# Latent tiles of an output projection moved beside the first expert tile's gathers, and diagonal products on sixteen 32x32 array tiles

**Profiler page.** One profiled execution on the slowest core, in us unless ns is written; L12 is line 12 of the kernel. 1 busy time (PEld: TensorE's weight loads), 2 busy tenths in 40 slices (PEclk: granted clock), 3 DMA queues, 4 the chain that ended last, 5 costly groups with the idle time before them and its releaser, 6 DMA issues. The chain is left out here.

```text
span 4082.0 us, 45601 instructions
## 1 busy us (share of the span) xinstructions
PE 2787.6 (68%) x15856; PEld 1167.7 (29%) x15856; DVE 2599.0 (64%) x5943; ACT 1269.3 (31%) x4042; POOL 1511.4 (37%) x1284
## 2 busy tenths in 40 slices
PE   2998966766566656666678875886776666666554
PEld 0565433322222222223222322633332222222111
DVE  1155268876676676677856654647887667666444
ACT  1122033332322322323335632623333222222222
POOL 0000034444444444444444442004444444444443
PEclk7998978878887888888899997987977787878777
DMA  8215099999999999999999997319999999999998
GB/s 336 76 70 214 21 393 421 411 412 421 421 420 420 420 412 417 419 421 411 419 420 391 419 421 317 119 74 414 418 413 410 421 419 411 419 421 418 421 421 341
DMA packets 220743, 1475.90 MB, mean 362 GB/s; under 512 B 28928, under 2 KB 31232, under 8 KB 54624
## 3 DMA queue, kind: packets, MB, share of 16 engines
q0 software_dynamic: 184320, 1342.26, 79.5%
q1 hardware_dynamic: 36192, 130.73, 8.4%
HBM read 1470.70 MB, written 2.20 MB: 361 GB/s over the span
## 5 line engine op out<-in xcount | busy, mean ns | idle before, releaser
L1027 POOL DMA_INDIRECT peer_UV<-in_peer_uv,peer_experts x1280 | 1511.2, 1181 | 2538.4 <-PE peer_psY L1520 1625.3
L1520 PE MATMUL peer_psY<-peer_UV,peer_diag 64*64 64x512 f32 x10240 | 1657.1, 770 | 1101.7 <-ACT peer_diag L1085 1065.7
L1379 DVE CUSTOM_DVE_ANT_0 peer_UV<-peer_UV,peer_h 128x1024 f32<-128x1024 f32 x1280 | 1563.8, 1224 | 969.2 <-DMA peer_UV<-in_peer_uv,peer_experts 966.6
L1520 PEld LDWEIGHTS peer_psY<-peer_UV,peer_diag 64*64 64x64 f32 x10240 | 384.9, 158 | 2177.1 <-ACT peer_diag L1085 1714.9
L1067 ACT ACTIVATE peer_act_out<-peer_dots 128x2 f32<-128x2 f32 x640 | 130.4, 204 | 2008.0 <-DVE peer_dots L1379 2007.6
L1085 ACT ACTIVATE peer_diag<-all_fold,peer_wgt 128x64 f32<-128x64 f32 x1280 | 375.4, 340 | 20.9
L1075 ACT ACTIVATE peer_wgt<-peer_act_out,peer_gate 128x1 f32<-128x1 f32 x1280 | 307.1, 286 | 21.5
L1434 PEld LDWEIGHTS peer_psq<-peer_hT,early_space 128*128 128x128 f32 x1536 | 190.0, 205 | 67.9 <-issue 56.8
L1434 PE MATMUL peer_psq<-peer_hT,early_space 128*128 128x128 f32 x1536 | 199.1, 291 | 10.2 <-DMA early_space<-in_peer_wq 8.4
L1434 PEld LDWEIGHTS peer_psq<-peer_hT,peer_wq 128*128 128x128 f32 x1024 | 129.1, 208 | 51.7 <-issue 39.9
L1434 PE MATMUL peer_psq<-peer_hT,peer_wq 128*128 128x128 f32 x1024 | 135.1, 295 | 12.0 <-DMA peer_wq<-in_peer_wq 10.7
(11 more groups left out here) (231 smaller groups left out, 2384.8 us busy)
## 6 DMA issues: line engine op xcount, KB each, us to landing
mod_W<-in_mod_wT SPq DMA_DIRECT2D x12, 2048.0 KB, 23.6
ab_WB<-in_mod_wT SPq DMA_DIRECT2D x48, 512.0 KB, 5.5
peer_UV<-in_peer_uv,peer_experts POOLq DMA_INDIRECT x1280, 11.1
peer_EW<-in_rg_w_inT SPq DMA_DIRECT2D x20, 512.0 KB, 7.8
early_space<-in_rg_w_inT SPq DMA_DIRECT2D x20, 512.0 KB, 3.5
early_space<-in_peer_wq SPq DMA_DIRECT2D x1, 7168.0 KB, 25.0
peer_wq<-in_peer_wq SPq DMA_DIRECT2D x1, 7168.0 KB, 25.1
ab_WA<-in_ab_w_in SPq DMA_DIRECT2D x1, 4096.0 KB, 17.7
```

The source lines that it names most:

```text
L1027: pool.indirect_dma_start(UV[:, g % RING, :], None, uv_tab, bass.IndirectOffsetOnAxis(ap=experts[:, j % 2, s : s + 1], axis=0)).then_inc(u ...
L1379: nc.vector.tensor_tensor_reduce(UV[:, r, 0:D], UV[:, r, 0:D], h[:, j % 2, :], 1.0, 0.0, ALU.mult, ALU.add, dots[:, g % DOTS : g % DOTS + ...
L1520: ins = nc.tensor.matmul(psY[held, i, :], diag[rows, g % DIAGS, :], UV[rows, g % RING, D + PART * c : D + PART * c + PART], start=(hd == 0 ...
```

**Starting point.**

| what | before |
|---|---|
| time, median of 3 | 4086.68 us |
| the profiled execution's own time | 4083.75 us |
| its span | 4082.0 us, 45601 instructions |
| busy share of the span | PE 68%, PEld 29%, DVE 64%, ACT 31%, POOL 37% |
| indirect gathers (q0) | 1342.26 MB, 79.5% of the 16 engines' span |
| direct transfers (q1) | 130.73 MB, 8.4% |
| instruction fetch (q8 and q14) | 2.05 MB and 0.87 MB |
| HBM over the span | 361 GB/s |
| mean granted TensorE clock | 0.841 |

**Computes.**

```python
# layer 0, mixer: gMLP beside attention, one output projection for both
y = jnp.concatenate([chunk_gmlp(za, ...), block_attention(q, k_all, v_all)], axis=-1) @ w_out
x = x + g1 * y

# each layer: PEER, 128 tokens at a time, 8 heads x 16 experts for each token
q = (tb @ wq).reshape(TOKEN_BLOCK, PEER_HEADS, 2, D_KEY // 2)
s = jnp.einsum('thsd,hskd->thsk', q, keys)
v_half, i_half = lax.top_k(s, PEER_TOPK)
cand = v_half[:, :, 0, :, None] + v_half[:, :, 1, None, :]
top_s, pos = lax.top_k(cand.reshape(..., PEER_TOPK * PEER_TOPK), PEER_TOPK)
gate = jax.nn.softmax(top_s)
ue = jnp.take(u_tab, eidx, axis=0)
ve = jnp.take(v_tab, eidx, axis=0)
act = jax.nn.gelu(jnp.einsum('td,ted->te', tb, ue)) * gate
y = jnp.einsum('te,ted->td', act, ve)
x = x + g2 * y
```

**Modification.**

`TILE` goes from 64 to 32. With it, a slot's product is sixteen matmuls of 32 partitions, 32 columns of weights and 256 moving columns, in place of four of 64, 64 and 512. The output projection keeps its two context tiles in the mixer; its four latent tiles (64 matmuls of 128x128x512) are issued at two matmuls for every three slots of PEER's tile 0 in layer 0, and VectorE adds each finished group to X there. Tile 1 can be normalised and its heads chosen only after that, so four heads are chosen in the second half of tile 0 and four in the first half of tile 1. The projection's weights lie where the query weights of heads 4 to 7 go, so those are loaded during tile 0. The query weights are laid out by head on the host and loaded and awaited by head, in both layers.

```diff
-TILE = 64
+TILE = 32
 D = 1024
 NTILE = P // TILE
 PART = D // NTILE
...
 # the mixer of layer 0
-                for n in range(2 * NT):
+                for n in range(2 * CT):
                     t, h = n // 2, n % 2
...
                         ins = nc.tensor.matmul(
-                            out, src[:, t * P : (t + 1) * P], WA[:, k, 512 * h : 512 * h + 512],
+                            out, src[:, t * P : (t + 1) * P], early.Wo[h][:, k, :],
                             start=(k == 0), stop=(k == DC - 1),
                         )
...
 # PEER: which head is chosen beside which
+            if j == 0:
+                found = [((0, hd + 1), 0)] if hd + 1 < HEADS else []
+                return found + ([((1, hd - 4), 6)] if hd >= 4 else [])
+            return [((1, hd + 4), 0), ((2, hd), 6)] if hd < 4 else [((2, hd), 4)]
...
+        LEAD_AT, LEAD_CALLS = 1, 2 * LT * DC
+        def lead_calls(g):
+            return [c for c in range(LEAD_CALLS) if LEAD_AT + 2 * c // 3 == g]
...
 # SyncE
-                sp.dma_start(wq[:, :, 2 * KEYS :], w[:, :, 2 * KEYS :]).then_inc(wq1_in, 16)
-                sp.dma_start(g2[:], mod_dram[s0, layer, 5].partition_broadcast(P)).then_inc(g2_in, 16)
+                if early is None:
+                    load_queries(range(1, HEADS))
+                    sp.dma_start(g2[:], mod_dram[s0, layer, 5].partition_broadcast(P)).then_inc(g2_in, 16)
+                else:
+                    sp.dma_start(g2[:], mod_dram[s1, layer, 2].partition_broadcast(P)).then_inc(lg_in, 16)
+                    load_queries(range(1, HEADS // 2))
+                    early.load(sp, io, mod_dram, ecol_in)
+                    for n in range(2):
+                        sp.wait_ge(ly_ready, LT * (n + 1))
+                        load_queries(range(HEADS // 2 + 2 * n, HEADS // 2 + 2 * n + 2))
+                    sp.wait_ge(ly_done, 2 * LT)
+                    sp.dma_start(g2[:], mod_dram[s0, layer, 5].partition_broadcast(P)).then_inc(g2_in, 16)
...
 # VectorE, after each finished group of the latent projection
+                            dve.wait_ge(ly_ready, n + 1)
+                            st.then(nc.vector.tensor_tensor(psL[n % 2], psL[n % 2], g2[...], ALU.mult))
+                            nc.vector.tensor_tensor(x, x, psL[n % 2], ALU.add).then_inc(ly_done, 1)
...
 # VectorE, add_tile: one operation for each of the NTILE x NTILE pieces
                                 nc.vector.tensor_tensor(
-                                    tmp[rows, cols], psY[held, i, :], g2[held, cols], ALU.mult
+                                    tmp[rows, cols], psY[held, i, 0:PART], g2[held, cols], ALU.mult
                                 )
...
 # TensorE, beside tile 0 of layer 0
+                def lead_pe(g):
+                    for c in lead_calls(g):
+                        n, k = c // DC, c % DC
+                        half, t = n // LT, n % LT
+                        src = early.uT[:, k, :] if k < GROUPS else early.yA[k - GROUPS]
+                        ins = nc.tensor.matmul(
+                            psL[n % 2], src[:, t * P : (t + 1) * P], early.Wo[half][:, k, :],
+                            start=(k == 0), stop=(k == DC - 1),
+                        )
...
 # TensorE, a slot's product
                             for c in range(NTILE):
                                 held = slice(TILE * c, TILE * c + TILE)
                                 for i in range(NTILE):
                                     rows = slice(TILE * i, TILE * i + TILE)
                                     ins = nc.tensor.matmul(
-                                        psY[held, i, :], diag[rows, g % DIAGS, :],
+                                        psY[held, i, 0:PART], diag[rows, g % DIAGS, :],
                                         UV[rows, g % RING, D + PART * c : D + PART * c + PART],
```

More of the change, by code:

```diff
@@ L749, in _ @@
                 pe.wait_ge(o_done, len(units))
-                pe.wait_ge(wout_in, 16)
+                pe.wait_ge(wout_in, 32)
                 pe.wait_ge(p_ready, len(units))
-                for n in range(2 * NT):
+                for n in range(2 * CT):
                     t, h = n // 2, n % 2
@@ L779, in __init__ @@
         self.space = m.sb("space", [P, 2 * KEYS * HEADS * (DC + 1)])
+        self.h, self.hTn, self.EW = m.sb("h", [P, 2, D]), m.sb("hTn", [P, 2, DC, P]), m.sb("EW", [P, 2, DC, P])
+        half = 2 * KEYS * HEADS * DC // 4
+        self.Wo = [
+            self.space[:, (2 + h) * half : (3 + h) * half].rearrange("p (k n) -> p k n", k=DC) for h in range(2)
+        ]
+        self.uT = self.EW[:].rearrange("p b c t -> p (b c t)").rearrange("p (g t) -> p g t", g=GROUPS)
+        second = [self.h[:, 1, :], self.hTn[:, 1, :, :].rearrange("p c t -> p (c t)")]
+        self.yA = [second[j // 2][:, j % 2 * SEQ : (j % 2 + 1) * SEQ] for j in range(NQ)]
         n = 0
@@ L857, in peer_stage, with choices_in @@
     NSLOT = M * SLOTS
[L860 to L865, removed]
+    FIRST = 1 if early is None else 2
+    def choices_in(j, hd):
+        if early is not None and j < FIRST:
+            if j == 0:
+                found = [((0, hd + 1), 0)] if hd + 1 < HEADS else []
+                return found + ([((1, hd - 4), 6)] if hd >= 4 else [])
+            return [((1, hd + 4), 0), ((2, hd), 6)] if hd < 4 else [((2, hd), 4)]
+        if j == 0:
+            found = [((0, hd + 1), 0)] if hd + 1 < HEADS else []
+            return found + [((1, hd), 6)]
+        if early is not None and j == M - 2:
+            return [((j + 1, i), at) for i, at in ((2 * hd - 1, 0), (2 * hd, 6)) if 0 <= i < HEADS]
+        return [((j + 1, hd), 4)] if j + 1 < M else []
+    order = [(0, 0)] + [jh for j in range(M) for hd in range(HEADS) for jh, _ in choices_in(j, hd)]
     turn_of = {jh: c for c, jh in enumerate(order)}
@@ L896, in peer_stage @@
         UV = m.sb("UV", [P, RING, 2 * D])
-        h = m.sb("h", [P, 2, D])
-        hT = m.sb("hT", [P, 2, DC, P])
+        h = early.h if early is not None else m.sb("h", [P, 2, D])
+        hT = early.hTn if early is not None else m.sb("hT", [P, 2, DC, P])
         qT = m.sb("qT", [P, 2, 2, P])
@@ L916, in peer_stage @@
         psS = m.ps("psS", [P, 2, 2, KEYS])
-        psY = m.ps("psY", [P, NTILE, PART])
-        wq0_in, wq1_in, keys_in = (m.sem(x) for x in ("wq0_in", "wq1_in", "keys_in"))
+        psY = m.ps("psY", [P, NTILE, 512])
+        wq_in = [m.sem(f"wq_in{hd}") for hd in range(HEADS)]
+        keys_in = m.sem("keys_in")
         mod2_in, g2_in, g2b_in = m.sem("mod2_in"), m.sem("g2_in"), m.sem("g2b_in")
@@ L926, in peer_stage @@
         )
-        exp0_done, exp_done, gate0_ready, gate_ready = (
-            m.sem(x) for x in ("exp0_done", "exp_done", "gate0_ready", "gate_ready")
-        )
+        exp_done, gate_ready = m.sem("exp_done"), m.sem("gate_ready")
+        exp1_done, gate1_ready = ([m.sem(f"{x}{j}") for j in range(FIRST)] for x in ("exp1_done", "gate1_ready"))
         uv_in = [m.sem(f"uv_in{r}") for r in range(RING)]
@@ L935, in peer_stage @@
         fin_sq, fin_std, fin_done, stored = (m.sem(x) for x in ("fin_sq", "fin_std", "fin_done", "stored"))
[L938 to L945, removed]
         E0 = (M - 2) * SLOTS
@@ L949, in peer_stage, with lead_ends @@
         NWORK = M * HEADS
+        LEAD_AT, LEAD_CALLS = 1, 2 * LT * DC
+        def lead_calls(g):
+            return [c for c in range(LEAD_CALLS) if LEAD_AT + 2 * c // 3 == g]
+        def lead_ends(n):
+            return LEAD_AT + 2 * (DC * n + DC - 1) // 3
+        LEAD_END = lead_ends(2 * LT - 1) + 4
+        psL = [psT[:, 512 * b : 512 * b + 512] for b in range(2)]
         def early_block(s):
@@ L962, in early_ends @@
             return BLOCK_AT + DC * (n + 1) if n < RB else BLOCK_AT + DC * RB + DC // 2 * (n - RB + 1)
[L964 to L969, removed]
+        psA = [p[:].rearrange("p a b k -> p (a b k)") for p in (psq, psS)]
+        early_gates = [psT[:, CTX * a : CTX * (a + 1)] for a in range(4)]
         def early_unit(u):
@@ L1033, in _, with square, root @@
                 st = Steps(act, act_step)
[L1034 to L1038, removed]
+                def square(t, junk):
+                    nc.scalar.activation(junk, X[:, T0 + t, :], ACT.Square, accum_out=ss[:, t : t + 1]).then_inc(sq_done, 1)
+                def root(a, b):
                     act.wait_ge(sq_done, b)
@@ L1042, in _ @@
                     ).then_inc(std_ready, 1)
+                for a, b in ((0, 1), (1, M if early is None else 2)):
+                    for t in range(a, b):
+                        square(t, UV[:, t % RING, 0:D])
+                    root(a, b)
                 def copy_hT(j):
@@ L1096, in exp_half, with lead_act @@
                     nc.scalar.activation(four, four, ACT.Exp).then_inc(exp_done, 1)
+                def lead_act(g):
+                    if g == LEAD_END + 6:
+                        copy_hT(1)
+                    for t in range(2, M):
```

(65 more changed lines are left out.)

182 lines of the change are left out of this document (103 added, 79 removed).

**Estimate beforehand.** It took DMA as the bound where gathers run and TensorE before the first gather. The sum was 4086.7 - 57.7 + 10 + 9 + 1 + 6 - 3, about 4052 us, range 4036 to 4080.

**Effect.** Run time went up by 0.82%.

| kernel | median us | ratio to before, 95% interval |
|---|---|---|
| before | 4086.03 | |
| changed | 4120.3 (4114.28 to 4123.72) | 1.0082 [1.0064, 1.0099] |

A forecast was written before the change was run, and what follows sets the result against it.

The forecast's parts named there:

- What bounds the kernel: Where gathers run, DMA is the bound at 416 to 420 GB/s; before the first gather, TensorE, with DMA idle.
- 57.7 us less before the first gather: Eight of the output projection's twelve groups leave the serial stretch, 57.7 us less, and fit under DMA beside tile 0.
- 10 us for the four heads' query weights, and 1 for a gate row: Beside gathers, 4.2 MB of query weights now load, 10 us more; a gate row loaded twice, 1 us more.
- 9 us for the fetch of 61,440 more instructions: A slot's product goes from 16 records to 64; fetching the added instructions, about 3.9 MB, costs 9 us.
- The tile additions: 6 us at the two exposed ends: Sixteen operations of an estimated 0.36 us replace four of 0.71: 2.9 us more at each exposed end, 6 us.
- No cost in the banks: PSUM banks shared by layer 1's early work: the prediction had no term for them.
- The steady slots should not move: In steady slots, even 2 us of TensorE products a slot hides under DMA's 2.5 us, so no change.
- Gains of 2 us at the last products, and 1 to 2 us in layer 1: Shorter last products give 2 us back; layer 1 not waiting for all query weights gives perhaps 1 to 2.
- The strongest way to the other side: Issuing 64 records takes 2.7 us in 1280 slots, TensorE bounds: about 250 us more, 4300 us; slower had chance 0.12.

**Why the prediction was wrong.**

The prediction was 4052 us (4036 to 4080), faster; measured were 4120.3 us against 4086.03, slower by 0.8%. The main cause is the 32x32 array tiles: with `TILE` put back to 64 and nothing else, the changed kernel took 4059.4 us, 61 us less, while the move of the projection by itself was worth only 33 to 39. The tiles cost by two ways of about the same size, which the prediction had at 6 and 9 us.

The first is the addition of each finished tile. Sixteen VectorE operations of 32x256 took 7.2 us at a tile's start, where four of 64x512 had taken 2.85, and in that time the seven gathers in flight ran out. With the addition cut to 7 of its 16 pieces and nothing else changed, the changed kernel took 4082.3 us, 38 us less; sixteen pieces put into a kernel with 64x64 tiles, and with PSUM banks of its own for layer 1's early work, cost 22 us (4072.3 against 4050.7), and 30 where a slot's product had 64 instructions already (4107.9 against 4078.0). The second is the fetch of instructions, since a slot's product now has 64 of them on TensorE and not 16: in that kernel the finer cut cost 27 us by itself (4078.0 against 4050.7), and 36 us where the addition had sixteen pieces already (4107.9 against 4072.3).

- **What bounds the kernel.** It said that DMA is the bound where gathers run, and TensorE before the first gather. That held between tile starts: the DMA share is 1.01 from 1000 to 2350 us before and 1.01 from 3800 to 3860 us in the changed kernel. At the tile starts of the changed kernel it did not, as DMA ran dry there.
- **57.7 us less before the first gather.** Held: the first gather is issued at 474.4 us and not at 536.7, 62 us earlier (57 with 64x64 tiles). The projection runs beside tile 0 under DMA.
- **10 us for the four heads' query weights, and 1 for a gate row.** This fits: tile 0 takes 13 us longer, with 64x64 tiles as well (12.7). The loads were not tested apart from the rest of the move.
- **9 us for the fetch of 61,440 more instructions.** The bytes were right (instruction queue q8 went from 2.05 to 5.98 MB), the term was mis-sized by three or more: with 64x64 array tiles, the same products cut into 64 instructions for each slot in place of 16 cost 27 us, and 36 with the longer additions. In 100 us of full engines the gathers lost 0.31 MB to 0.09 MB of instructions, so these bytes cost the gathers more than their size. Queue q8's share of the engines' time, which the page gives, would have been the better measure: it rose by 0.4% of the span, 16 us. What makes the loss larger still was not tested and stays open.
- **The tile additions: 6 us at the two exposed ends.** This is the step that failed: the additions cost 22 to 38 us. An operation took 0.42 us, not 0.36, and all sixteen 4.35 us more than the four of before, not 2.9. That is the small error: half the columns did not halve the time, and 0.69 us for 512 columns and 0.42 for 256 make 0.15 us of it fixed. The large one is that the other eight additions were taken to be hidden behind the gathers. They lie in a chain that ends in an issue: addition, first product of the new tile, free buffer, next gather. Before, the gap was 6.4 us and DMA stayed full; 4.35 us more made it 10 us, and DMA fell to shares of 0.79 and 0.54 in two windows of 5 us. The Trainium skill, "VectorE: DVE Perf Modes", section on the TRN2 errata, gives (N + 151)/0.96 ns for an f32 `tensor_tensor` addition of N elements. By that formula of the Trainium skill, as an estimate, 512 elements take 691 ns and 256 take 424. The trace agrees within 1%: the multiplications here took 688 and 420 ns.
- **No cost in the banks.** The prediction passed over the diff's smaller half: to find four banks for the small tiles' sums, layer 1's early work had to share those of the queries and to keep a single set of gate sums. With 64x64 tiles, sharing the banks took 4059.4 us and own banks 4050.7, 8.6 us, by a wait of ScalarE for VectorE's scans, four times about 7 us.
- **The steady slots should not move.** TensorE did hide, as said (2.38 us for two slots, while DMA takes about 5), but the slots moved: from 2.52 or 2.53 us each to 2.55, with 64 instructions for a slot, in 64x64 tiles just as in 32x32 ones. In 100 us of full engines the gathers got 0.7% less, through the fetch.
- **Gains of 2 us at the last products, and 1 to 2 us in layer 1.** The last two slots' products did take 2.38 us in place of 3.55, but they began 1.1 us later after the last gather's issue, and the end grew by 4.3 us, as much as the addition did. In layer 1 nothing was gained: from its first query product to its first gather it is 17.2 us with the move alone and 16.8 before.
- **The strongest way to the other side** was that 64 small instructions make TensorE the bound, at 2.7 us a slot. It needs 2.38 us for two slots, 1.2 a slot. The time did end on the other side, by another way.

The terms, as ratios to before: the move alone 0.9905; 64 instructions for a slot +0.0076; additions +0.0060; the two together a further 0.0015, within the uncertainty; shared banks +0.0029. They make 1.0085, and the change measured 1.0082. So no cost of the small array tiles in themselves, or of their lower clock, can be told from nothing, to within some 13 us. The move alone, 33 to 39 us less, stays some 5 to 11 us short of what its start and tile 0 show (57 us less and 13 more), spread thinly over the later tiles; what takes them stays open.

**What to carry to other kernels.**

In a loop bound by fetches with a fixed number in flight, ask of every pause how long the last fetch in flight lasts, and not how busy the engine is: here 6.4 us between issues left DMA full, and 10 us left DMA idle for 3.4. Smaller array tiles are paid elsewhere, in records to fetch, in pieces to read out of PSUM, and in banks; with TensorE idle for a third of the time they had nothing to win. Where DMA is full, count added instructions as DMA traffic, here at about three times their bytes. And when a change has two halves, undo one of them first: the move alone was 0.95% faster, and the small tiles alone cost 1.5%.

**What the runs showed of the hardware.**

- Fetching instructions takes DMA time from gathers when the engines are full. 240 more packets of 16.4 KB on the instruction queue (365 packets with 5.98 MB, for 125 with 2.05) cost 27 us in the kernel with 64x64 tiles. The Trainium skill, "Runtime: NRT & Kernel Launch", section "Instruction fetch mechanics", says that the instruction memory is refilled in blocks of 16 KiB and that crossing one is mostly hidden. The block size agrees with the trace. That the crossing is hidden holds for the engine, whose products took no longer (1.98 or 3.48 us for two slots, with 16 instructions a slot 1.95 or 3.63), but not for this kernel's time where DMA bounds it.
- TensorE's granted clock depended on how the same arithmetic was cut. With 32x32 tiles TensorE was busy for about half of the steady slots and stayed at the lower of its two levels (0.50, 1.2 GHz, from 3800 to 3860 us), with a mean of 0.71 in the span; with 64x64 tiles, and with as many instructions, the mean was 0.84. The time did not show it, within some 13 us: TensorE had slack at either level.

```profile
3800.00:3860.00 60.00, 28.53 (x768) 12.52 (x768) 29.60 (x48) 14.50 (x60) 31.54 (x25) 0.50 1.01 420
```

- Sixteen 32x32 products of 256 columns (two slots in 2.38 us at the lower clock) were faster than four 64x64 products of 512 columns at that clock (3.55 to 3.69 us), but slower than those at the full clock (1.95 us).
